# Norm weights turned on TensorE and written as whole rows, and a reordered router chain in a two-block transformer kernel

## The diff under test

The four vectors are no longer written element by element from `gsc` and `mod`. In the second `down` group TensorE transposes them into `ps[7]`, VectorE copies the 24 and 8 rows of 128 numbers to `modr`, and GpSimd writes those rows to DRAM; it waits for these writes before it fills `same_c`. In the router's chain the root `(4, 1)` of ScalarE goes ahead of `(5, 0)`; the copy `turned_right(0)` of VectorE goes ahead of `add_mix(1, h)`; the product `route(0)` of TensorE goes between the two transposes of `t` = 1; and `unread` runs 13 matmuls in place of 16.

```diff
--- before.py
+++ after.py
@@ -1150,10 +1150,10 @@
                     pool.wait_ge(s_ada_mul.sem, s_ada_mul.after(n - ADA))
                 pool.dma_start(ada[n % ADA][:, :], wv[:, k, D * c:D * c + D]).then_inc(s_ada[n % ADA], 16)
 
-            pool.wait_ge(s_gsc.sem, s_gsc.after("scales"))
-            pool.dma_start(spread[SLOTS:SLOTS + 3, :].rearrange("n (k p) -> p n k", p=P), gsc[:, 1:4, :], allow_slow_non_contiguous=True).then_inc(s_gains, 16)
-            pool.dma_start(spread[SLOTS + 3, :].rearrange("(k p) -> p k", p=P), mod[:, 24:32], allow_slow_non_contiguous=True).then_inc(s_gains, 16)
-            pool.wait_ge(s_x_turned.sem, s_x_turned.after("mod"))
+            pool.wait_ge(s_gsc.sem, s_gsc.after("turned"))
+            for n_, r0, rn in ((0, 0, 24), (3, 32, KT)):
+                pool.dma_start(spread[SLOTS + n_:SLOTS + n_ + rn // KT, :].rearrange("n (k p) -> (n k) p", p=P), modr[r0:r0 + rn, :]).then_inc(s_gains, 16)
+            pool.wait_ge(s_gains, 32)
             fill(same_c[:, :], 0.0)
             for b in range(4):
                 fill(same_c[32 * b:32 * b + 32, 32 * b:32 * b + 32], 1.0)
@@ -1188,7 +1188,6 @@
             pool.wait_ge(s_filled.sem, s_filled.after(n_const[0]))
             n_const[0] += 1
             pool.wait_ge(s_pv2.sem, s_pv2.after(ATT_H // 2 - 1))
-            pool.wait_ge(s_gains, 32)
             pool.wait_ge(s_averaged.sem, s_averaged.after(("h", 1), 0))
             pool.dma_start(gM_row[:, :], spread[SLOTS + ROW_GAIN1:SLOTS + ROW_GAIN1 + 1, :].broadcast_to([P, D])).then_inc(s_gains, 16)
             pool.wait_ge(s_mixed2.sem, s_mixed2.after(7))
@@ -1618,8 +1617,8 @@
             token_square(0, 0)
             token_square(0, 1)
             mix_square(3, 1)
+            token_root(4, 1)
             token_root(5, 0)
-            token_root(4, 1)
             turned_left(0)
             act.wait_ge(s_x_turned.sem, s_x_turned.after("shift"))
             act.activation(shift_logits[:, :], ps[CONST_BANK][:, 0:36], ACT.Copy).then_inc(s_shifted.sem, s_shifted.event("logits"))
@@ -2013,6 +2012,10 @@
                     split_lo(dve, last_chunk + 1)
                     if g == ("down", DEPTH - 1, 0):
                         conditioning()
+                    if g == ("down", DEPTH - 1, 1):
+                        dve.wait_ge(s_x_turned.sem, s_x_turned.after("weights"))
+                        dve.tensor_copy(modr[0:24, :], ps[7][0:24, 0:P])
+                        dve.tensor_copy(modr[32:40, :], ps[7][0:KT, P:2 * P]).then_inc(s_gsc.sem, s_gsc.event("turned"))
                     product_done(dve, g)
                     for t in range(2):
                         c0 = DOWN_FROM[l] if kind == "down" else UP_FROM[l]
@@ -2346,9 +2349,9 @@
             token_sum(0)
             mix_sum(1)
             mix_gain(3, 1)
+            turned_right(0)
             for h in range(2):
                 add_mix(1, h)
-            turned_right(0)
             token_sum(1)
             turned_right(1)
 
@@ -2827,16 +2830,20 @@
                         mod_rows(pe, 3 * l + 2)
 
                 def turn_mod(j, k):
-                    if j == 1 and k == 3:
+                    if i == 0 and j == 1 and k == 3:
                         pe.wait_ge(s_mod.sem, s_mod.after("rows", 5))
                         pe.transpose(ps[7][:, 0:P], modr[:, :], ident[:, :]).then_inc(s_x_turned.sem, s_x_turned.event("mod"))
+                    if i == 1 and j == 1 and k == 3:
+                        pe.wait_ge(s_gsc.sem, s_gsc.after("scales"))
+                        pe.transpose(ps[7][0:24, 0:P], gsc[:, 1:4, :].rearrange("p n k -> p (n k)"), ident[:, :])
+                        pe.transpose(ps[7][0:KT, P:2 * P], mod[:, 24:32], ident[:, :]).then_inc(s_x_turned.sem, s_x_turned.event("weights"))
 
                 for i in range(1, FT):
                     gemm(pe, ("up", l, i), ("n2", l), T, c0=UP_FROM[l],
                          between=last_rows_of_mod if l == DEPTH - 1 and i == FT - 1 else None)
                 for i in range(4):
                     gemm(pe, ("down", l, i), None, T, c0=DOWN_FROM[l],
-                         within_chunk=turn_mod if l == DEPTH - 1 and i == 0 else None)
+                         within_chunk=turn_mod if l == DEPTH - 1 and i < 2 else None)
 
             def scores2(m):
 
@@ -3026,12 +3033,12 @@
                 o = pe.matmul(ps[CONST_BANK][:, 0:36], mod[:, 24 + k:25 + k].broadcast_to([P, P]), wr[:, k, :], start=False, stop=(k == KT - 1))
             o.then_inc(s_x_turned.sem, s_x_turned.event("shift"))
             pe.wait_ge(s_params.sem, s_params.after("wr"))
-            for h in range(2):
-                turn_tokens(1, h)
+            turn_tokens(1, 0)
             route(0)
+            turn_tokens(1, 1)
             route(1).then_inc(s_routed.sem, s_routed.event())
             drained(pe, ("out2", 0, 3))
-            unread(16, 7)
+            unread(13, 7)
             pe.wait_ge(s_picked.sem, s_picked.after())
             pe.wait_ge(s_consts.sem, s_consts.after("third"))
             for t in range(2):
```

## The computation

```python
mod = (c_act @ w_ada[l] + b_ada[l])[:, None, :]
sh1, sc1, ga1, sh2, sc2, ga2 = jnp.split(mod, 6, axis=-1)
...
mix = jnp.concatenate([attn, hg], axis=-1) @ w_out[l]
x = x + ga1 * rmsnorm(mix, ln1_post[l])
h = rmsnorm(x, ln2_pre[l]) * (1.0 + sc2) + sh2
y = hierarchical_moe(h, w_router_group[l], ...)      # h @ router weights, top group, top 2 of 8 experts
x = x + ga2 * rmsnorm(y, ln2_post[l])
```

## The kernel as it stood

| | before |
|---|---|
| time, median of 3 (lowest to highest) | 1110.23 us (1106.94 to 1114.17) |
| profiled execution, its own time | 1104.57 us |
| its span in the trace | 1102.8 us |
| TensorE busy | 1065.5 us, 97% |
| VectorE, ScalarE, GpSimd busy | 688.9, 521.4, 100.9 us |
| HBM traffic over the span | 259 GB/s |

### Its profile

One profiled execution on the slowest core, in us unless ns is written; L12 is line 12 of the kernel. 1 busy time (PEld: TensorE's weight loads), 2 busy tenths in 40 slices (PEclk: granted clock), 3 DMA queues, 4 the chain that ended last, 5 costly groups with the idle time before them and its releaser, 6 DMA issues.

```text
span 1102.8 us, 20823 instructions
## 1 busy us (share of the span) xinstructions
PE 1065.5 (97%) x8486; PEld 920.8 (83%) x8486; DVE 688.9 (62%) x1303; ACT 521.4 (47%) x912; POOL 100.9 (9%) x169
## 2 busy tenths in 40 slices
PE   8999999999999999999999998999999999999995
PEld 7888899999999888889999998998999655555452
DVE  5685798888854667698899864788556611111114
ACT  4544766565643454576556644574463211121113
POOL 5010000000000000000000030000100031222210
PEclk9999999999999999999999998999999999999998
DMA  9664476786656545376777568744258699999994
GB/s 279 216 227 145 154 229 180 204 227 207 196 177 187 172 138 194 128 239 184 209 216 204 177 110 211 192 153 115 80 193 360 246 415 416 414 415 415 414 408 157
DMA packets 201951, 253.75 MB, mean 230 GB/s; under 512 B 22020, under 2 KB 181297, under 8 KB 189569
## 3 DMA queue, kind: packets, MB, share of 16 engines
q1 hardware_dynamic: 187406, 223.65, 60.9%
q0 software_dynamic: 14032, 28.63, 7.8%
q10 hardware_dynamic: 419, 0.16, 0.1%
HBM read 274.39 MB, written 11.55 MB: 259 GB/s over the span
## 4 chain that ended last, share of the span: by engine, by line
PE 79%; DMA 7%; DVE 7%; ACT 5%; issue 2%; SPq 0%; DVEq 0%; ACTq 0%; POOLq 0%
PE ps L920 17%; PE ps L921 17%; PE ps L922 17%; PE ps L3080 10%; PE ps L3093 5%; DMA raw<-in_w_down 2%; DMA we<-in_w_exp_gate 2%; DMA over_wlo<-in_w_exp_gate 2%; DVE wlo L874 2%; ACT whi L854 1%; PE ps L813 1%; PE ps L2638 1%; PE ps L2600 1%; PE ps L3054 1%; ACT xhi L879 1%
## 5 line engine op out<-in xcount | busy, mean ns | idle before, releaser
L920 PE MATMUL ps<-xhi,whi 128*128 128x272 f32 (+2 forms) x1312 | 386.8, 295 | 7.4 <-DVE xlo L889 2.9
L921 PE MATMUL ps<-xlo,whi 128*128 128x272 f32 (+2 forms) x1312 | 375.9, 286 | 0.0
L922 PE MATMUL ps<-xhi,wlo 128*128 128x272 f32 (+2 forms) x1312 | 374.9, 286 | 0.0
L874 DVE TENSOR_TENSOR wlo<-raw,whi 128x2048 fp32r<-128x2048 f32 (+1 forms) x112 | 252.1, 2253 | 99.8 <-ACT whi L854 99.5
L854 ACT ACTIVATE whi<-raw 128x2048 fp32r<-128x2048 f32 (+1 forms) x112 | 210.8, 1883 | 182.4 <-PE ps L922 172.9
L920 PEld LDWEIGHTS ps<-xhi,whi 128*128 128x128 f32 x1312 | 247.9, 189 | 16.4 <-issue 12.4
L921 PEld LDWEIGHTS ps<-xlo,whi 128*128 128x128 f32 x1312 | 247.8, 189 | 1.1 <-issue 0.5
L922 PEld LDWEIGHTS ps<-xhi,wlo 128*128 128x128 f32 x1312 | 247.6, 189 | 0.0
L922 PE MATMUL ps<-hhi,wlo 128*128 128x272 f32 (+2 forms) x384 | 110.3, 287 | 3.7 <-issue 3.7
L920 PE MATMUL ps<-hhi,whi 128*128 128x272 f32 (+2 forms) x384 | 111.8, 291 | 0.8 <-DVE wlo L874 0.7
L921 PE MATMUL ps<-hlo,whi 128*128 128x272 f32 (+2 forms) x384 | 110.6, 288 | 0.0
(11 more groups left out here) (515 smaller groups left out, 1753.6 us busy)
## 6 DMA issues: line engine op xcount, KB each, us to landing
raw<-in_w_up SPq DMA_DIRECT2D x88, 512.0 KB, 5.2
raw<-in_w_in SPq DMA_DIRECT2D x32, 1024.0 KB, 5.4
ada<-in_w_ada POOLq DMA_DIRECT2D x48, 512.0 KB, 5.3
raw<-in_w_down SPq DMA_DIRECT2D x16, 896.0 KB, 4.6
raw<-in_w_exp_up SPq DMA_DIRECT2D x11, 1024.0 KB, 20.3
raw<-in_w_exp_gate SPq DMA_DIRECT2D x10, 1024.0 KB, 11.3
raw<-in_w_exp_down SPq DMA_DIRECT2D x10, 1024.0 KB, 14.8
raw<-in_w_out SPq DMA_DIRECT2D x8, 1024.0 KB, 5.0
```

The costliest lines, as they stand in the source:

```text
L874: dve.tensor_tensor(wlo[SLOT[n]][:, 0:nk, :], raw[n % RAW][:, 0:nk, :], whi[SLOT[n]][:, 0:nk, :].bitcast(F32), ALU.subtract).then_inc(s_w_ ...
L920: pe.matmul(dst, ah, bh, start=first, stop=False, **kw)
L921: pe.matmul(dst, ah, bl, start=False, stop=False, **kw)
L922: return pe.matmul(dst, al, bh, start=False, stop=last, **kw)
```

## On the chip

Faster: a run takes 0.92% less time than it did.

| | before | whole change |
|---|---|---|
| median of timed executions | 1109.03 us (6 executions) | 1099.82 us (6 executions) |
| lowest to highest | 1106.94 to 1114.17 us | 1097.42 to 1102.10 us |
| ratio, 95% interval | | 0.9908, 0.9888 to 0.9929 |
| profiled execution: its own time, its span | 1104.57, 1102.8 us | 1102.10, 1100.3 us |
| TensorE busy | 1065.5 us | 1067.8 us |

The change makes the kernel 9.2 us faster by the medians. The ratio is worked out from all of the executions and is not the quotient of the two medians, which is 0.9917.

The account below looks back on a forecast made before the run. TensorE was taken to set the pace up to the experts, except where it waits for weights. Terms of -5.8 (writes), +0.4 (transposes) and -0.9 (router) sum to -6.3 us, from 1110.2 to 1103.9 us, range 1099.5 to 1108.0 us.

Parts of the forecast that it names:

- Rows of 512 bytes free the queues: Where the vectors are written to DRAM: 32 rows of 512 bytes should leave the queues free for loads of w_down.
- The third group will take what the second takes: 5.8 us: Down product: between residual additions, the third group should fall from 21.86 us to the second's 16.06 us, 5.8 us off.
- net forecast for the writes: Row-wise writes in the down product: 5.8 us off the path, less some 0.4 us for the added transposes.
- The added transposes cost 0.4 us: Down product: two transposes between matmuls should cost TensorE some 0.4 us; VectorE's copies and GpSimd's later fills have slack.
- The router's part brings 0.9 us: Router: three of 16 unread matmuls fewer are worth up to 1.0 us, 0.9 usable; new order 0.1 us or nothing.
- Fewer unread matmuls keep the clock low through the sorting: Strongest way to slower: lower clock doubles the 8.20 us of sorting, giving 1112.1 us; chance of over 1% slower 0.03.
- What is won ahead of the experts shifts the end: After the router, experts' loads wait for buffers that TensorE frees, so time won earlier should shift the end as well.

## Review

### Why the prediction named the right cause and made it too small

The main cause of the 9.2 us (1109.03 to 1099.82 us, ratio 0.9908 with 0.9888 to 0.9929) is that 4,096 element-wise writes of four bytes no longer hold up the loads of w_down for the third group of the last `down` product. In the trace of before this cost TensorE 7.6 us there: its last chunk started 5.1 us late, when its weights were ready, and ran 2.5 us longer at a lower clock. The new writes alone gave a ratio of 0.9915 (1101.05 us); the old writes put back beside the new ones, to rows that nobody reads, took the kernel back to 1107.85 us.

Point by point:

- *Rows of 512 bytes free the queues.* Right. A load of 896 KB lands in 4.6 us where it took 23.5 us, and TensorE has no idle time there. The Trainium skill, in "DMA: Bandwidth & Descriptors", section "Why small descriptors are slow (HBM only)", puts a fixed overhead of some 3 cycles on each packet. By that page my estimate for 4,096 writes, 256 on each of 16 DMA engines, is about 256 x 4 cycles at the 850 MHz of its section "Where 436 GB/s comes from", or 1.2 us; the trace shows about 20 us of 6 to 38 GB/s, so the direction agrees and the size does not.
- *The third group will take what the second takes: 5.8 us.* This is the step that failed. It took VectorE's residual additions for the ends of TensorE's groups, and they were not. TensorE had run the last matmul of the second group at 661.77 us, but the addition came at 663.49 us, 1.4 us later than usual; this made the third group look too short (21.86 us for TensorE's 23.25 us) and the second, its yardstick, too long (16.06 us for 15.61 us). On TensorE the second group was undisturbed and the third lost 23.25 - 15.64 = 7.6 us. The net forecast for the writes was 5.4 us; the two traces show 7.4 us, the timed comparison of this part alone 8.0 us. Why the addition came late stays open; with the router's part alone, and the old writes in place, it was 5.7 us behind the last matmul, and with the row-wise writes alone 0.3 us.
- *The added transposes cost 0.4 us.* Too high. They hold 0.24 us of the chain, and the group that has them takes TensorE 15.83 us in place of 15.61 us.
- *The router's part brings 0.9 us.* Not confirmed. With it alone the kernel took 1109.07 us against 1109.07 us (ratio 0.9988 to 1.0012); on top of the new writes it brought 0.7 us, unresolved. Single traces show more: the whole change starts the expert products at 856.12 and 856.34 us, the new writes alone at 858.23 us, and of these 2 us 1.0 us is left at the end (spans of 1100.3, 1100.4 and 1101.4 us). The gap it was to close, TensorE's unread matmuls outlasting VectorE's choice, differs with the clock of the execution: 0.9 us in the trace that I read, 2.0 us in the trace of the new writes alone (choice at 841.36, counts at 843.34 us), and in a second trace of the kernel before, with a full clock, the gap was reversed: TensorE waited 0.74 us for VectorE with all 16 matmuls. A wait that is there in one execution and not in the next is not worth its length in that trace.
- *Fewer unread matmuls keep the clock low through the sorting.* Did not happen. The matmuls of the sort start 0.24 to 0.25 us apart after as before, at a granted clock of 1.00.
- *What is won ahead of the experts shifts the end.* The timed executions agree with it (8.0 us less with the new writes alone, of 7.4 us won in the traces), but the first two traces do not show it. They had 7.75 us at the end of the first block and 2.5 us at the end of the kernel, since the trace of after ran the router's products at half clock (6.94 us in place of 3.66 us) and that of before at full clock; another 1.4 us go between the start of the expert products and the end, and why is open. The new order is not needed for that: the old order with the new writes had the low clock as well (6.88 us), and the router's part alone left the median where it was. All six traces of altered kernels have it and the two of the unaltered kernel have little or none, so what decides it stays open; it is no part of the timed gain that these runs could find.

The predicted time was 1103.9 us; the measured one, 1099.82 us, is at the lower end of the range of 1099.5 to 1108.0 us. That it still lies inside says little for the sum: the term of the writes was 2.0 us too small by the traces, and the 0.9 us of the router are not shown. What the traces give for the cause (5.8 to 7.6 us) is less than the timed medians (8.0 us for the writes alone, 8.7 and 9.2 us for the whole change). The remaining 1 to 2 us lie within the intervals, and may be executions with a longer hold-up than those that were traced, since the kernel before scatters over 9 us (1105.93 to 1114.88 us in 23 executions) and the changed one over 5 us. That was not shown.

### What to carry to other kernels

A write of a few kilobytes can be the dearest transfer of a kernel when it goes number by number: look for loads whose time to landing is several times that of their like, and read which transfer was issued just ahead. Turn such a vector on TensorE while it is busy anyway (0.24 us here) and write it as rows. To price a disturbed stage, mark its ends by the rows of the engine that sets the pace, not by those of an engine that follows it (here the following one was 1.4 us late, and 5.8 us came out in place of 7.6), and compare it with the stages on both sides of it. And ask how long the stage can do without its loads (some 17 us here): a hold-up of 13.0 us was free, one of 23.5 us cost idle time and then clock.

### What the runs showed of the hardware that I had not expected

- Element-wise writes hold up the queue of the weights too, not only their own. In 5 us it had 20 packets in place of 912, for 16 KB of writes. The hold-up is not in proportion to their number: the load takes 4.6 us without them, 13.0 us beside 1,024 numbers and 23.5 us beside 4,096.
- TensorE also stopped with no semaphore to wait for: 3.3, 3.7, 3.9 and 4.3 us of "issue" at the longest, in the four traces with all four vectors written element by element, and nothing of the kind there in the four others. In the trace of before it is this row, between two passes over one tile:

```profile
675.58 0.39 PE L922 MATMUL ps<-hhi,wlo 128*128 128x256 f32 x1 [3.70 <-issue]
```

- The likely reason for most of these stops is that TensorE's instructions are fetched by the same DMA engines. Instruction packets (q8) show at 650 to 655 us after the change, and in the trace of before none from 650 to 670 us. In three of the four traces TensorE goes on 2.3 to 2.5 us after the next packet of q8 (673.08 and 675.58 us in the trace of before). The Trainium skill, in "Runtime: NRT & Kernel Launch", section "Instruction fetch mechanics", has each engine refill its instructions in blocks of 16 KiB over a DMA queue of its own, mostly hidden; the packets of 0.02 MB in the q8 line agree with that, the stops show the case that is not hidden. The fourth stop does not fit: with the router's part alone TensorE stood from 664.26 to 667.52 us, while the next packet of q8 came at 674.83 us, so its cause stays open; only a stop of 0.3 us that ended at 677.35 us, 2.5 us after that packet, is like the three. No run here isolates the fetching of instructions: weights and instructions were late together, and in the trace of before the weights alone would have held the last chunk until 677.6 us.
- After 4.4 us of idle time in the stall of before, the granted clock fell to a mean of 0.62 and 0.69 in two windows of 5 us, so it spent more than half of them at the lower of its levels, 1.2 in place of 2.4 GHz. In the router's chain it fell in seven of eight traces, by windows of 5 us for 3 to 14 us in all, and the unaltered kernel had it in one trace and not in the other. Of the six timed executions of the whole change the fastest, 1097.42 us, has a mean clock of 0.996 and the slowest, 1102.10 us, one of 0.988.
